# One more block at the end of an encoder step: twelve streams of TensorE products that nobody reads

**Profiler page.** One profiled execution on the slowest core, in us unless ns is written; L12 is line 12 of the kernel. 1 busy time (PEld: TensorE's weight loads), 2 busy tenths in 40 slices (PEclk: granted clock), 3 DMA queues, 4 the chain that ended last, 5 costly groups with the idle time before them and its releaser, 6 DMA issues. The chain is left out here.

```text
span 2134.7 us, 46659 instructions
## 1 busy us (share of the span) xinstructions
PE 2027.6 (95%) x20636; PEld 1905.3 (89%) x20636; DVE 1144.3 (54%) x1578; ACT 546.2 (26%) x1012; POOL 205.2 (10%) x291
## 2 busy tenths in 40 slices
PE   8998999998999999999999988879999999999998
PEld 8997778996999999997998877668998899999997
DVE  5335775555555555335566643426655565655433
ACT  2004774113211011001237433334212211010111
POOL 5000000100100000110000244420010100000000
PEclk9998999999999999999999999999999999999999
DMA  4234112452223322432221000014341223332322
GB/s 133 80 121 141 53 37 60 129 139 88 77 83 88 88 87 80 111 89 60 60 80 50 17 4 5 4 38 126 109 158 50 59 81 88 88 88 83 86 82 78
DMA packets 299361, 169.77 MB, mean 80 GB/s; under 512 B 10328, under 2 KB 294176, under 8 KB 299200
## 3 DMA queue, kind: packets, MB, share of 16 engines
q1 hardware_dynamic: 294976, 151.25, 24.7%
q10 hardware_dynamic: 4224, 16.12, 2.0%
HBM read 155.94 MB, written 11.41 MB: 78 GB/s over the span
## 5 line engine op out<-in xcount | busy, mean ns | idle before, releaser
L259 PE MATMUL psum<-words_r,weights_high_r 128*128 128x272 f32 (+1 forms) x7808 | 1495.1, 291 | 7.4 <-PEq L179 3.7
L259 PEld LDWEIGHTS psum<-words_r,weights_high_r 128*128 128x128 f32 x7808 | 1232.0, 189 | 19.3 <-issue 15.2
L259 PE MATMUL psum<-words_r,weight_ring_r 128*128 128x272 f32 (+1 forms) x3904 | 1130.1, 289 | 0.0
L259 PEld LDWEIGHTS psum<-words_r,weight_ring_r 128*128 128x128 f32 x3904 | 737.4, 189 | 0.0
L205 DVE TENSOR_SCALAR weights_high_r<-weight_ring 128x1024 fp32r<-128x1024 f32 (+1 forms) x258 | 177.8, 689 | 523.8 <-PE psum L259 519.8
L210 DVE TENSOR_TENSOR weight_ring_r<-weight_ring,weights_high_r 128x1024 fp32r<-128x1024 f32 (+1 forms) x264 | 319.3, 1210 | 11.2 <-ACT weights_high_r L350 2.4
L2033 ACT ACTIVATE words<-words 128x544 f32<-128x544 f32 x44 | 29.0, 659 | 451.7 <-DVE words L1951 451.7
L405 POOL TENSOR_TENSOR words<-words,words 128x544 f32<-128x544 f32 x35 | 61.5, 1758 | 780.6 <-ACT words L392 780.6
L2794 PE MATMUL psum<-words 64*64 64x64 f32 (+1 forms) x3168 | 93.8, 241 | 20.0 <-issue 16.9
L2794 PEld LDWEIGHTS psum<-words 64*64 64x64 f32 x3168 | 74.0, 140 | 35.7 <-issue 32.5
L210 DVE TENSOR_TENSOR words_r<-words,words_r 128x544 fp32r<-128x544 f32 (+5 forms) x124 | 88.3, 719 | 9.3 <-ACT words_r L1296 3.7
(11 more groups left out here) (344 smaller groups left out, 1972.7 us busy)
## 6 DMA issues: line engine op xcount, KB each, us to landing
weight_ring<-in_ffn_w_gate_up_dram SPq DMA_DIRECT2D x88, 512.0 KB, 3.8
weight_ring<-in_xa_w_kv_dram SPq DMA_DIRECT2D x32, 512.0 KB, 3.9
weight_ring<-in_ffn_w_down_dram SPq DMA_DIRECT2D x32, 448.0 KB, 3.7
weight_ring<-in_sb_w_qkv_dram SPq DMA_DIRECT2D x24, 512.0 KB, 3.8
weight_ring<-in_xa_w_q_dram SPq DMA_DIRECT2D x16, 512.0 KB, 4.0
weight_ring<-in_xa_w_o_dram SPq DMA_DIRECT2D x16, 512.0 KB, 3.9
weight_ring<-in_ffn_w_down_dram SPq DMA_DIRECT2D x16, 512.0 KB, 4.0
weight_ring<-in_sb_w_o_dram SPq DMA_DIRECT2D x8, 512.0 KB, 3.9
```

The source lines that it names most:

```text
L259: last = nc.tensor.matmul(c.psum[0:job.m(u), job.bank(q) + h, 0:w], weights[:, k, :], x[:, k, h * w:(h + 1) * w], start=job.opens(u) and k ...
```

**Timings so far.**

| | before |
|---|---|
| time, median of 2 runs | 2129.8 us (2127.56 to 2132.04) |
| span of the profiled execution | 2134.7 us |
| TensorE (PE) busy | 2027.6 us, 95%, 20636 products |
| weight loads (PEld) busy | 1905.3 us, 89% |
| VectorE (DVE) busy | 1144.3 us, 54% |
| ScalarE (ACT) busy | 546.2 us, 26% |
| GpSimd (POOL) busy | 205.2 us, 10% |

**Task.**

```python
def trunk(x, mem_k, mem_v, sb_past_k, sb_past_v, rw_state0, rw_shift0, p):
    for layer in range(DEPTH):                     # DEPTH = 2
        h = rms_norm(x, p['norm_mix'][layer])
        if layer % N_MIXERS == 0:
...
            o = stick_breaking_attention(q, k, v, past_len)
            x = x + o.reshape(h.shape) @ p['sb_w_o'][j]
        else:
...
            out, state, shift, v_first = rwkv7_time_mix(
...
            x = x + out
        h = rms_norm(x, p['norm_xattn'][layer])
        x = x + memory_cross_attention(h, mem_k[layer], mem_v[layer], p['xa_w_q'][layer], p['xa_w_o'][layer])
        h = rms_norm(x, p['norm_ffn'][layer])
        x = x + swiglu_ffn(h, p['ffn_w_gate_up'][layer], p['ffn_w_down'][layer])
    y = rms_norm(x, p['norm_final'])
...
```

**Patch.** A function `steady_products` is added, and called once as the last statement of `build`. It opens one more block. VectorE converts 128x2048 float32 words to bf16. TensorE issues 227 products with 128 output rows each: 30, 16 and 17 of 512 columns, 16, 17 and 17 of 272, 16 each of 384, 320 and 128, all in fp32r; 17 of 272 and 17 of 512 in bf16, after a wait for the conversion; and 32 of 272 columns in fp32r, that take 64 rows of weights each, the upper and the lower 64 in turn. The moving and the stationary operands are what earlier blocks left in SBUF; the PSUM banks written are 0, 1 and 2. Nothing reads the results and no output depends on them.

```diff
--- before.py
+++ after.py
@@ -3328,6 +3328,43 @@
                 nc.scalar.copy(s_kt[:, 2 * g:2 * g + 2, :], c.psum[:, 6 + g % 2, :].rearrange("p (j n) -> p j n", j=2)).then_inc(cached_copied, 1)
 
 
+def steady_products(c, hidden):
+
+    nc = c.nc
+    x, xl = hidden.high, hidden.low
+    words_bf = nc.alloc_sbuf_tensor_at("bf_words", [P, 4, 512], BF16, offset=c.base, align_bytes=4)
+    halved = c.sem("words_halved")
+    with c.stage() as block:
+        @block.vector
+        def _(dve):
+            nc.vector.tensor_copy(words_bf[:], x.bitcast(F32)[:, 0:4, 0:512]).then_inc(halved, 1)
+
+        @block.tensor
+        def _(pe):
+            def w(i):
+                return c.high_r[:, i % 2, (i // 2) % 8, :]
+
+            def run(n, cols, bank, weights, moving, start=False):
+                for i in range(n):
+                    nc.tensor.matmul(c.psum[:, bank(i), 0:cols], weights(i), moving(i), start=start or i < 2, stop=True, skip_group_check=True)
+
+            run(30, 512, lambda i: i % 2, w, lambda i: x[:, i % 20, 0:512])
+            run(16, 512, lambda i: i % 2, w, lambda i: x[:, i % 20, 0:512])
+            run(16, 272, lambda i: 2, w, lambda i: x[:, i, 0:272])
+            run(17, 512, lambda i: 0, w, lambda i: x[:, i % 20, 0:512])
+            run(16, 384, lambda i: i % 2, w, lambda i: x[:, i % 20, 0:384])
+            run(17, 272, lambda i: i % 2, lambda i: w(i // 2), lambda i: x[:, i // 2, (i % 2) * 272:(i % 2) * 272 + 272])
+            run(16, 128, lambda i: i % 2, w, lambda i: x[:, i, 0:128])
+            run(17, 272, lambda i: i % 2, lambda i: w(0), lambda i: x[:, 0, 0:272], start=True)
+            run(16, 320, lambda i: i % 2, w, lambda i: x[:, i, 0:320])
+            pe.wait_ge(halved, 1)
+            run(17, 272, lambda i: i % 2, lambda i: c.ident_bf[:], lambda i: words_bf[:, i % 4, 0:272])
+            run(17, 512, lambda i: i % 2, lambda i: c.barred[:] if i % 2 else c.ident_bf[:], lambda i: words_bf[:, i % 4, 0:512])
+            for i in range(32):
+                r = slice(64 * (i % 2), 64 * (i % 2) + 64)
+                nc.tensor.matmul(c.psum[:, i % 2, 0:272], w(i // 2)[r], x[r, i // 2, 0:272], start=i < 2, stop=True, skip_group_check=True)
+
+
 def build(nc, ins, outs):
     with ExitStack() as ctx:
         c = Core(nc, ctx, ins, outs)
@@ -3450,6 +3487,7 @@
         wkv(c, spaces, A, B, r_out, k_out, v_out, A, states_stored)
         gn = GroupNorm(c, A, bonus, gate_low, c.region(2, k=2, t=D), out_parts)
         attend_memory(1, o_job, None, None, c.vec["norm_final"], gn)
+        steady_products(c, hidden)
 
 
 # ---- launch: one core; inputs and outputs as the reference has them ----
```

**Estimate beforehand.** TensorE's stream, added bare behind the last store, was taken to set the cost: 37.0 us at full clock + 2 us low clock + 1 us block entry = 40 us, to 2170 us (1.9% more), range 2165 to 2176 us.

**Outcome.** Slower: a run takes 1.9% more time than it did.

| | before | changed |
|---|---|---|
| time, median of 2 runs | 2129.8 us (2127.56 to 2132.04) | 2169.57 us (2165.46 to 2173.69) |
| ratio | | 1.019, 95% interval 1.0161 to 1.0219 |
| span of the profiled execution | 2134.7 us | 2163.7 us |
| PE busy | 2027.6 us, 20636 products | 2058.7 us, 20863 products |

The account below looks back on a forecast made before the run.

Parts of the forecast that it names:

- The sum at the full clock: TensorE's 227 products, 81,200 columns, in the new block at the full clock: 34.5 + 2.5 = 37.0 us.
- The rule used: Cost of TensorE's products in the new block: 0.425 ns a column plus 11 ns a product as fixed cost.
- every weight load hidden: In the new block's TensorE stream, weight loads were taken as hidden, as in the kernel before, within the 37.0 us.
- a way to 2168 us: New block's last 32 products: those on the two row halves overlap in pairs, costing 2 us instead of 4.
- a fourfold cost of the columns: New block's 16 fp32r products of 128 columns cost four times their columns, +2.6 us; slower by over 2%: chance 0.33.
- taken as fp32r: The new block's bf16 products were costed as fp32r ones within the 37.0 us.
- The low clock: At the new block's start TensorE, idle since about 2125 us, is below the full clock: 2 us of loss.
- Opening a block: Entering one more block at the kernel's end, a barrier and a branch: estimated at 1 us.
- the last store land at about 2130.2 us: Kernel's end before the change: last store lands at about 2130.2 us of a 2134.7 us span; the block starts after.

**Why the prediction was right, and which of its terms were not.**

**What the change costs.** The main cause is TensorE's own stream of 227 products, laid end to end behind the last store, where nothing can cover it. It takes 37.70 us from the first product's start to the last one's end. With the products left out and only the conversion kept, the kernel measured 1.0007 of the kernel before (0.9988 to 1.0026), and its trace is 1.5 us longer behind the old work; with them the ratio is 1.0184 (1.0157 to 1.021) in five more runs. The prediction was 40 us, to 2170 us; the change measured 2169.57 us, a ratio of 1.019 whose interval, 1.0161 to 1.0219, reaches over the 2% mark.

**The sum at the full clock: 37.0 us predicted, 35.7 us measured.** 35.69 us is the block's time in the kernel in which TensorE was kept busy ahead of it, so that the whole block ran at 2.4 GHz. The rule used was 0.425 ns a column and 11 ns a product, from steps of 126.5 ns at 272 columns and the growth of the recorded durations from 272 to 512 columns, with every weight load hidden.

- For fp32r it gives 229 ns at 512 columns and 174 ns at 384, and 230 and 176 ns were measured, some +0.1 us together. Ends that are only modelled gave the right slope between 272 and 512 columns; below, they did not.
- For the 32 products of 64 rows it gives 126.5 ns each, 4.05 us in all, and 2.25 us was measured. Upper and lower half of the rows ran side by side; with all 32 products on the same half the stream took 4.27 us. The prediction named this only as a way to 2168 us, and it is what happened. This is its largest wrong term, -1.8 us. The Trainium skill, "TensorE: Matmul & The Clock Gate", Part 3 on packing small matmuls, says that products on different row groups run concurrently; this case agrees, with a factor of 1.9 (4.27 over 2.25) for two halves.
- For 128 columns in fp32r it gives 65 ns, and 108 ns was measured, +0.7 us. The prediction held a fourfold cost of the columns (229 ns by its rule) for unlikely by the recorded durations, rightly, but it took the weight loads for hidden, and here they most likely set the step. The step was 111 ns once the stream was under way, and products of 8 columns with 128x128 float32 weights in the kernel before stepped by 111 ns too, so the columns of the product did not set it. Nor does each product cost as much to issue: the 64-row products, with a load each, stepped by 70 ns. In bf16 the 128-column stream stepped by 55 ns, with loads that lasted 98 ns instead of 195. What is left is the load of 128 columns of float32 weights; no run had the weights' type changed alone. That the loads were busy through the whole 1.73 us of the stream does not tell, since they were so at 272 columns as well (2.00 of 2.00 us). The Trainium skill, "TensorE: Matmul & The Clock Gate", in its section on LDWEIGHTS, has a load at the number of columns over 1.2, 107 ns for 128. The step under way was 4 ns above that; the recorded duration of a load, 195 ns, was not that number. The Trainium skill, on the same page in the section on weight-path perf modes, says that fast weight load is on for 128 weights when the type is not FP32; the shorter loads in bf16 agree.
- The two bf16 streams were taken as fp32r. It is faster: 216 ns at 512 columns (the second half of that stream starts its products at 2159.19 to 2160.92 us, eight steps of 216 ns) and 116 ns at 272, -0.3 us together. The Trainium skill, "TensorE: Matmul & The Clock Gate", in the section "Wait — 56ns, not 53.3ns?", has N over 2.4 GHz plus about 2.5 ns for N columns, which is 216 and 116 ns. The trace agrees in bf16, but not in fp32r (230 and 125 ns). The Trainium skill, on the same page under "Back-to-back issue gap", also gives 131 ns for a sustained product of 512 columns; no stream here was that fast, and the measured 216 and 230 ns decide.

With +0.1, -1.8, +0.7 and -0.3 us, the 37.0 us become 35.7 us.

**The low clock: 2 us predicted, 2.0 us measured.** The prediction read the loss from a restart early in the kernel, where 4 us had a mean clock of 0.61. That is 3 us at half speed, which lose 1.5 us; the 2 us put down were more than the reading gives. At the start of the block the granted clock was 0.50, the 1.2 GHz level, and products of 512 columns took 427 ns instead of 230. A mean clock of 0.76 over the 8.92 us of the first stream is 4.3 us at half speed. With TensorE kept busy while the stores ran, the block began at 1.00 and took 35.69 us instead of 37.70. The whole kernel was not seen to be faster for it (ratio 1.0186, 1.0151 to 1.022), as the added products delayed the block by 1.14 us. In another execution of the changed kernel the block took 37.36 us, so the loss was 1.7 us there.

**Opening a block: 1 us predicted, 0.3 us measured.** The 1 us was a guess that no row supported. The 7.08 us between VectorE's last old instruction and the new block are not new: the kernel before has 7.03 us between that instruction and its end. What is added is 7.08 + 0.25 - 7.03 = 0.3 us, with the 0.25 us between the last product and the end. In the kernel with the conversion as the only work of the block, 1.5 us less the 1.2 us of the conversion leave 0.3 us too.

**Where the errors met.** 37.0 + 2 + 1 = 40 us against 35.7 + 2.0 + 0.3 = 38.0 us. The prediction is 2 us too high against the trace and 0.2 us against the difference of the times, 39.8 us. The agreement with the time is partly luck: whole executions of one kernel lie 17 us apart (2125.25 to 2142.7 us), with the granted clock of the old part, and the two medians carried 1.8 us of that. A measured ratio of 1.0184 with an interval 0.0053 wide can't decide between 38 and 40 us. One reading was wrong without effect: the prediction let the last store land at about 2130.2 us, where its row ends. That row is the issue; the stores' traffic ran on for more than 2 us behind it, to about 2132.7 us. Since the 7.0 us up to the end of the kernel did not change, no term hung on it.

**What to carry to other kernels.**

Work added behind the last store was paid for in full here. To forecast such work, add it up from steps between starts, one type and one shape at a time, at the clock that TensorE has after the wait. In this kernel the moving columns set the step at 272 columns and more. At 128 columns it was 111 ns in fp32r, most likely the load of the weights, and half of that in bf16. A product on half of the rows came at half the price only when its neighbour used the other half. Compare what happens between fixed points of two traces, not their spans: here the spans differed by 29.0 us and the change was 38.0 us.

**What the runs showed of the hardware that was not expected.**

- An fp32r product costs more than its columns at 2.4 GHz: 230 ns against 216 ns in bf16 at 512 columns, 125 against 116 at 272, 6 to 8% more. At 1.2 GHz nothing is on top: the fp32r products took 427 ns, which is 512 columns at 1.2 GHz. What sets the excess was not tried.
- The clock fell behind a stretch in which TensorE was idle for 0.7 us only, and later stayed up through 1.5 us without any product. This is the kernel with the added products, which begin at 2124.35 us:

```profile
2120.00:2123.90 3.90, 3.20 (x30) 3.05 (x28) 1.45 (x2) 0.92 (x3) 0.00 (x0) 1.00 0.00 2
...
2124.35:2127.30 2.95, 2.95 (x9) 2.37 (x8) 2.64 (x6) 2.59 (x6) 0.00 (x0) 0.50 0.35 139
```

  Up to 2123.9 us the clock is at 1.00; the last 3.2 us of that hold products of 8 columns, with one pause of 0.70 us, and the first of the transposes. When the added products begin the clock is at 0.50 already, and stays there for 3 us of them. Between 2133.82 and 2135.36 us no product runs, and it stays at 1.00. What decides between the two is not shown.
- The order of banks made no difference: 230 ns a product of 512 columns with two banks in turn and with one bank alone.
